# Second layer: queries formed head by head from unsplit float32 weights, routed in groups of two heads

**Profiler page.** One profiled execution on the slowest core, in us unless ns is written; L12 is line 12 of the kernel. 1 busy time (PEld: TensorE's weight loads), 2 busy tenths in 40 slices (PEclk: granted clock), 3 DMA queues, 4 the chain that ended last, 5 costly groups with the idle time before them and its releaser, 6 DMA issues. The chain is left out here.

```text
span 2014.0 us, 23287 instructions; the slowest of 8 cores (1951.2 to 2014.0 us)
## 1 busy us (share of the span) xinstructions
PE 1346.2 (67%) x9002; PEld 1257.3 (62%) x9002; DVE 1401.8 (70%) x2414; ACT 671.9 (33%) x868; POOL 662.8 (33%) x507
## 2 busy tenths in 40 slices
PE   6999999999977774899898988897774000000003
PEld 5996999999977774898898987665563000000002
DVE  3354357799868864666777756668856698777787
ACT  4233343444755651333333334435452000000002
POOL 0000002244334434133434312000100778777671
PEclk9888888999988987899999989999766555555556
DMA  6324345788688888899999994335151998999993
GB/s 209 105 84 146 126 145 191 258 258 268 198 269 273 283 272 287 281 326 318 315 329 317 307 320 168 96 127 197 74 207 65 306 316 289 328 331 335 327 334 137
DMA packets 127806, 479.20 MB, mean 238 GB/s; under 512 B 12880, under 2 KB 47312, under 8 KB 101840
## 3 DMA queue, kind: packets, MB, share of 16 engines
q1 hardware_dynamic: 66128, 242.80, 36.4%
q0 software_dynamic: 61568, 234.91, 35.0%
HBM read 443.59 MB, written 34.08 MB: 237 GB/s over the span
## 5 line engine op out<-in xcount | busy, mean ns | idle before, releaser
L264 DVE TENSOR_TENSOR w_lo<-raw,w_hi 128x2048 fp32r<-128x2048 f32 x141 | 324.7, 2303 | 198.6 <-ACT w_hi L256 165.1
L256 ACT ACTIVATE w_hi<-raw 128x2048 fp32r<-128x2048 f32 x141 | 269.3, 1911 | 258.3 <-DMA raw<-in_peer_v 153.1
L406 PE MATMUL acc_e<-ident,xn_e 128*128 128x128 f32 x32 | 6.9, 404 | 457.7 <-DVE xn_e L391 457.7
L288 PE MATMUL acc_pu<-h_hi_p,w_lo 128*128 128x256 f32 x1024 | 302.0, 295 | 0.0
L406 PEld LDWEIGHTS acc_e<-ident,xn_e 128*128 128x128 f32 x32 | 6.2, 218 | 459.0 <-DVE xn_e L391 459.0
L286 PE MATMUL y<-a_hi,w_hi 128*128 128x256 f32 x688 | 202.0, 294 | 49.1 <-DVE w_lo L264 29.8
L735 POOL DMA_INDIRECT far_expert_row<-in_peer_v,far_index x64 | 144.4, 2256 | 273.5 <-DVE x_rest L763 233.7
L286 PE MATMUL acc_pu<-h_hi_p,w_hi 128*128 128x256 f32 x688 | 205.8, 299 | 40.7 <-DVE w_lo L264 39.1
L1019 DVE SCALAR_TENSOR_TENSOR expert_row<-expert_row,h_rows 128x1024 f32<-128x1024 f32 x128 | 160.6, 1256 | 84.0 <-DMA expert_row<-in_peer_u_rows,expert_index 83.1
L288 PEld LDWEIGHTS acc_pu<-h_hi_p,w_lo 128*128 128x128 f32 x1024 | 211.0, 206 | 0.0
L287 PE MATMUL acc_pu<-h_lo_p,w_hi 128*128 128x256 f32 x688 | 202.7, 295 | 0.0
(11 more groups left out here) (421 smaller groups left out, 3701.0 us busy)
## 6 DMA issues: line engine op xcount, KB each, us to landing
raw<-in_peer_u SPq DMA_DIRECT2D x64, 1024.0 KB, 7.2
raw<-in_peer_v SPq DMA_DIRECT2D x64, 1024.0 KB, 20.2
raw<-in_peer_wq SPq DMA_DIRECT2D x16, 1024.0 KB, 6.3
expert_acts<-acts_ring POOLq DMA_DIRECT2D x64, 256.0 KB, 6.7
expert_gates<-sub POOLq DMA_DIRECT2D x8, 2048.0 KB, 15.9
sub<-expert_acts SPq DMA_DIRECT2D x15, 1024.0 KB, 19.8
a_gate<-expert_gates SPq DMA_DIRECT2D x15, 1024.0 KB, 29.3
raw<-in_a_w_in SPq DMA_DIRECT2D x12, 1024.0 KB, 5.1
```

Of the source, the lines that this page charges most:

```text
L256: act.activation(self.hi(k), self.raw[:, c % RAW, :], ACT.Copy).then_inc(self.hi_ready, 1)
L264: eng.tensor_tensor(self.lo(k), self.raw[:, c % RAW, :], self.hi(k).bitcast(F32), ALU.subtract).then_inc(self.lo_of[c][0], 1)
L288: return pe.matmul(out, llo, rhi, start=False, stop=last)
L406: last = pe.transpose(bank[k][:, m * P:(m + 1) * P], xn[:, at + m, k * P:(k + 1) * P], self.ident[:])
```

**Old kernel.**

| | before |
|---|---|
| time, median of 3 runs | 2021.06 us |
| time of the profiled execution | 2015.75 us |
| its span, slowest core (core 4) | 2014.0 us |
| spans of the 8 cores | 1951.2 to 2014.0 us |
| PE / DVE / ACT / POOL busy | 67% / 70% / 33% / 33% |
| DMA, whole span | 479.20 MB, 238 GB/s |

**Task.**

```python
q = (hf @ w_q).reshape(n_tok, PEER_HEADS, 2, PEER_HALF)           # 1024 -> 8 x 2 x 128
sub = jnp.einsum('thpc,hpkc->thpk', q, sub_keys)                  # 8 x 2 x 128 scores
top_s, top_i = lax.top_k(sub, 16)                                 # best 16 of each half
cand_s = top_s[:, :, 0, :, None] + top_s[:, :, 1, None, :]        # 16 x 16 sums
best_s, best_pos = lax.top_k(cand_s, 16)
expert_idx = take_along_axis(top_i[:,:,0]*128 + top_i[:,:,1], best_pos)
gates = jax.nn.softmax(best_s, axis=-1)
act = jnp.einsum('cd,ced->ce', xb, u[idx])                        # 128 gathered rows of u a token
y = jnp.einsum('ce,ced->cd', g * gelu(act), v[idx])               # 128 gathered rows of v a token
```

**Modification.** The second layer's query weights are stored so that one 1 MB chunk holds one head, as 16 blocks of 128 x 128. TensorE takes a chunk as float32 from the ring, without high and low part, as the stationary operand; 16 matmuls give the turned queries of a head. The normed rows too are kept whole: ScalarE and VectorE write four blocks each. The head before is scored half a head later, and ScalarE copies queries and scores to SBUF head by head. Routing goes in groups of two heads (`ROWS_GROUP = 2`), the product with the keys is done by VectorE, the first group is routed while later heads are formed, heads 2 and 3 before the first dot, and the rest in pieces between the dots of heads 0 to 5. The first chunk of the next product is split by `expert_rows` ahead of the dots. `lead=False` takes the split of the first query chunk out of the product before. `norm_parts`, `router` and `peer` take the new cases.

```diff
+ROWS_GROUP = 2
...
-    def expert_rows(self, layer, span, h_hi, h_lo, u_rows, v_rows, sub):
+    def expert_rows(self, layer, span, wq, u_rows, v_rows, next_src):
...
+            self.begin(PH, True, ctx, f"pq{layer}", whole=range(PH), used=(asked, 1))
...
+                @block.sync
+                def _(sp):
+                    sp.dma_start(keys[:], self.a["peer_keys"][layer]).then_inc(keys_sem.sem, 16)
+                    self.load_rest(sp, PH, wq)
+                    self.load_first(sp, PH, next_src)
...
                 def _(pool):
-                    look_up(pool, 0)
                     for n, (kind, s) in enumerate(order):
-                        if (kind, s) == ("u", 3 * TOPK):
-                            look_up(pool, 1)
...
+                    norm.roots(act)
+                    norm.highs(act)
+                    for k in range(PH):
+                        asked_to_sbuf(k)
+                        if k:
+                            scored_to_sbuf(k - 1)
+                        if k == 2:
+                            for half in range(2):
...
+                    scored_to_sbuf(PH - 1)
+                    self.split_hi(act, None, PH)
...
                     def index_rows(g):
+                        look_up(dve, g)
+                        pick(dve, g)
...
+                        if place == (0, 4):
+                            sums(dve, 1)
+                        if place == (0, 8):
+                            places(1)
+                        if place == (0, 12):
+                            index_rows(1)
+                        if place == (1, 4):
+                            unit(4)
+                        if place == (1, 12):
+                            unit(5)
...
+                        if place == (5, 6):
+                            index_rows(3)
+
+                    norm.rows(dve)
+                    norm.lows(dve)
+                    unit(0)
+                    unit(1)
+                    sums(dve, 0)
+                    places(0)
                     index_rows(0)
+                    unit(2)
+                    unit(3)
+                    self.split_lo(dve, PH)
                     dve.wait_ge(made.sem, made.base + 2)
-                    less_max(0)
-                    softmax(0)
...
+                    norm.turns(pe)
+                    for k in range(PH):
+                        self.chunk_split(pe, k)
+                        if k >= 2:
+                            pe.wait_ge(asked_out.sem, asked_out.base + k - 1)
+                        raw = self.raw[:, (self.chunks + k) % RAW, :]
+                        for half in range(2):
+                            for kk in range(DK):
+                                if k == 0 and half == 0:
+                                    norm.ready(pe, kk)
+                                w = slice((half * DK + kk) * P, (half * DK + kk + 1) * P)
+                                last = pe.matmul(asked_bank[k % 2][:, half * P:(half + 1) * P], raw[:, w], h[:, kk, :],
+                                                 start=kk == 0, stop=kk == DK - 1)
+                            if half:
+                                last.then_inc(asked.sem, 1)
+                            elif k:
+                                if k == 1:
+                                    pe.wait_ge(keys_sem.sem, keys_sem.base + 16)
+                                score(k - 1)
+                        if k in (1, 2):
+                            rows_of_h(k - 1)
+                    score(PH - 1)
...
-                self.product_rows("o", h_hi, h_lo, OWN, 4, a["b_w_o"], next_src, self.add_to_x(OWN), squares=True)
+                self.product_rows("o", h_hi, h_lo, OWN, 4, a["b_w_o"], next_src, self.add_to_x(OWN), squares=True, lead=False)
...
-        "peer_wq": np.stack([slices_turned(f(peer_w_q)[0]), slices_rows(f(peer_w_q)[1])]),
+        "peer_wq": np.stack([slices_turned(f(peer_w_q)[i]) for i in layers]),
```

More of the change, by code:

```diff
@@ L335, in rsqrt_steps, with norm_parts @@
         ch.link(dve, dve.tensor_tensor(y, y, t, ALU.mult))
-    def norm_parts(self, tag, gain, h_hi, h_lo, span, ctx, bank, xn=None, at=0, made=False, first=False, squared=False, junk=None):
+    def norm_parts(self, tag, gain, h_hi, h_lo, span, ctx, bank, xn=None, at=0, made=False, first=False, squared=False, junk=None, whole=False):
         sq = self.counter("norm_squares")
@@ L378, in highs @@
                     act.wait_ge(self.counter("gains_landed").sem, 16)
-                for k in range(DK):
+                for k in range(0, DK, 2 if whole else 1):
                     act.wait_ge(turned.sem, turned.base + k + 1)
@@ L395, in lows @@
                     dve.wait_ge(self.counter("gains_landed").sem, 16)
-                for k in range(DK):
+                for k in range(1, DK, 2) if whole else ():
+                    dve.wait_ge(turned.sem, turned.base + k + 1)
+                    dve.tensor_scalar(h_hi[:, k, 0:room], bank[k][:, 0:room], g[:, k:k + 1], None, ALU.mult).then_inc(lo_done.sem, 1)
+                for k in () if whole else range(DK):
                     dve.wait_ge(hi_done.sem, hi_done.base + k + 1)
@@ L410, in ready @@
             def ready(eng, k):
-                eng.wait_ge(lo_done.sem, lo_done.base + k + 1)
+                if whole:
+                    by = (hi_done, lo_done)[k % 2]
+                    eng.wait_ge(by.sem, by.base + k // 2 + 1)
+                else:
+                    eng.wait_ge(lo_done.sem, lo_done.base + k + 1)
             def close():
@@ L416, in close @@
                         s.base += c
-                for s in (turned, hi_done, lo_done):
-                    s.base += DK
+                turned.base += DK
+                for s in (hi_done, lo_done):
+                    s.base += DK // 2 if whole else DK
         return Norm
@@ L504, in product_turned, with product_rows @@
             self.end()
-    def product_rows(self, tag, h_hi, h_lo, span, total, src, next_src, finish=None, beside=None, heads=None, norm=None, squares=False):
+    def product_rows(self, tag, h_hi, h_lo, span, total, src, next_src, finish=None, beside=None, heads=None, norm=None, squares=False, lead=True):
         done = self.counter("rows_done")
@@ L518, in product_rows @@
             place = lambda k, m: order(k).index(m) + 1
-            self.begin(total, next_src is not None, ctx, tag, (3, 3) if span.by_rows else (2, 2), (), (done, n), bool(far))
+            self.begin(total, lead and next_src is not None, ctx, tag, (3, 3) if span.by_rows else (2, 2), (), (done, n), bool(far))
             far_made, far_first = self.counter("h_far_made"), self.counter("far_first_added")
@@ L665, in peer @@
         wq, u, v = a["peer_wq"][layer], a["peer_u"], a["peer_v"]
+        if span.by_rows:
+            self.expert_rows(layer, span, wq, a["peer_u_rows"], a["peer_v_rows"], next_src)
+            return
         with ExitStack() as kept, ExitStack() as ctx:
[L667 to L671, removed]
+            ring = self.tensor(f"acts_ring{layer}", [P, RING, PER_STORE * NEAR], ctx=kept)
+            far = self.far_tensors(kept)
+            sub = self.tensor(f"sub{layer}", [P, 2 * NKEY * GT], ctx=kept)
             h_hi = self.tensor(f"h_hi_p{layer}", [P, DK, span.width], F32R, ctx)
@@ L691, in scalar @@
                         pass
[L693 to L704, removed]
+                self.product_turned(f"pq{layer}", h_hi, h_lo, PH, wq, u, qT, span.width, lambda n: span.width, LoadKeys, norm)
+                self.sub_scores(qT, keys, keys_sem, sub, layer, span, (h_hi, h_lo, far))
             self.expert_acts(layer, h_hi, h_lo, u, sub, v, ring, far)
@@ L842, in sub_scores, with router @@
                     s.base += 2
-    def router(self, ctx, layer, sub, best, picks, located):
-        U = GROUP
+    def router(self, ctx, layer, sub, best, picks, located, U=GROUP):
         s2 = self.tensor(f"scores_less_8{layer}", [P, 4, NKEY], ctx=ctx)
@@ L873, in top16, with halves @@
                     marks[n] = ch.mark(step(*one_set))
-        def halves(dve, group, two):
+        def halves(dve, group, members):
             sets = []
-            for n in (2 * two, 2 * two + 1):
+            for n in members:
                 unit = group * U + n
@@ L933, in router @@
         return halves, sums, locate, look_up, pick, hot
-    def expert_rows(self, layer, span, h_hi, h_lo, u_rows, v_rows, sub):
+    def expert_rows(self, layer, span, wq, u_rows, v_rows, next_src):
         c, ch = self.counter, self.dve
-        units, groups = PH, PH // GROUP
-        per_group = GROUP * TOPK
+        U = ROWS_GROUP
+        units, groups = PH, PH // U
+        per_group = U * TOPK
         picked = PH * TOPK
@@ L951, in expert_rows @@
         located, added, turned, made = (c(n) for n in ("places_located", "rows_added", "own_rows_turned", "own_rows_made"))
+        keys_sem, asked, asked_out, scored, scored_out, lessened = (
```

(113 more changed lines are left out.)

8 lines of the change are left out of this document (3 added, 5 removed).

**After the run.** The edit saved 1.2% of the run time.

The changed kernel takes 1992.24 us (median of 4 runs, 1991.95 to 1995.56); the kernel before took 2020.5 us beside it. The ratio is 0.988, 95% interval 0.986 to 0.991: faster by 1.2%. The forecast was 1981 us, range 1967 to 2000. Some executions of every kernel run longer, with the cores of one die at a lower granted clock; they stand in the medians, and the ratios leave them out.

What follows compares the result with a forecast made beforehand. The gather was taken to bound the second part, its start setting the end. An earlier start of 42 us, less 6 for weight chunks, plus 5 for DMA share, gave 41 us net: about 1981 us, range 1967 to 2000.

Steps and rivals of the forecast that it cites:

- 42 for the start: Second layer's expert stage: first index at about 1518 us, so the gather begins 42 us earlier.
- 6 for weight chunks beside the gather: Expert stage: about two of five 1 MB chunks of the next product load beside the gather, costing 6 us.
- the last term: Routing beside the gather: of the 5 to 10 us lost before to lower DMA share, about 5 come back.
- the gather bounds the stage and its start sets the end: Second layer's 256 gathers of 512 KB: DMA engines full at 333 GB/s, 1.57 us a row, VectorE busy 37.4 in 50.
- a head takes 2.8 us: Forming queries on TensorE: 0.14 us a float32 matmul, about 2.8 us for 16 with scores and transposes.
- routing two heads takes about 9.5 us: VectorE before the first index: half the elements and no trip to GpSimd, estimated at 9.5 us.
- the dots begin 41 us earlier: Start of the dot products: about 1526 us, 41 us earlier, behind the split of the next weight chunk.
- The way by which it would have ended slower: Unsplit matmuls three times dearer, dots only 10 us earlier, DMA share 0.89 over 250 us: about 2035 us; chance 0.03.

**Why the prediction was right, and which step of it missed.**

The main cause of the gain: the gather of 256 expert rows, 512 KB each, keeps the DMA engines busy (share 0.96 in the mean) until the stage ends, and it starts 36 us earlier. In the mean of the eight cores the first gather is issued 28.7 us after the scaling of the normed rows instead of 64.6. The stage then takes what the DMA engines have to move, at their rate: 134.2 MB at 321 GB/s before, 418 us; 137.0 MB at 320 GB/s now, 428 us. So 25 of the 36 us are left at the end of the stage. In three variants of the changed kernel, with starts at 28, 38 and 42 us, it took 419, 415 and 420 us.

The forecast had 41 us for the stage: 42 for the start, less 6 for weight chunks beside the gather, plus 5 for a better DMA share. Measured are 36, less 9, less 2. The largest miss is the last term, and its main cause is that the first dot waits for a weight split that it does not need. With the split moved between the dots of the last head, the rate rose to 326 GB/s and the stage ended 9.8 us earlier. That is one profiled execution of each kernel.

- That the gather bounds the stage and its start sets the end: right, with one limit. It was read from a DMA share of 1.00 at 333 GB/s with VectorE at 37 us of 50. The limit is that weights which used to load before the gather now load beside it. When the gather was held until all queries were formed, it started 11.7 us later on core 5 and the stage ended 2.4 us later, with some 3 MB less to move beside it.
- That a head takes 2.8 us: wrong in size. The line of 32 matmuls in 4.53 us was read as 0.14 us a matmul. A float32 matmul of the program is two such records, so one costs 0.27 us at a granted clock of 0.81 and 0.22 us at 1.0, and a head takes 4.0 to 5.3 us. The count could have been taken from the program: eight heads times two halves are 16 scoring matmuls, and the line says 32. The Trainium skill, "FP8 and Floating Point Precision", section "TensorE Precision Notes", gives true FP32 four passes through the array; the trace agrees in cost: such a matmul of 128 columns takes 0.27 us, one of 512 columns with high and low part 0.26 us at the same clock. The index came 36 us earlier instead of 42.
- That routing two heads takes about 9.5 us after the second head's scores: right in size. On core 5 it was 10.8 us, from 1523.1 to 1533.9.
- That the dots begin 41 us earlier: wrong, and this is the step that cost most. They began 19 us earlier in the mean, 11 to 17 us earlier on cores 0 to 3. ScalarE makes the high part of the next product's first chunk only when the last head is scored, VectorE stands at the low part, and the slots of the ring are all asked for. The prediction named this split in front of the dots and gave it no price, as it had the last head done at about 1519 us. With the split moved the stage ended 14 us earlier on cores 0 to 3, where the DMA engines had run dry for 6 to 8 us. On cores 4 to 7 they had not run dry, and it ended 6 us earlier; 1.4 us of this are an earlier start, and the rest is open, within the spread from core to core.
- A term that the sum did not have: the work of TensorE breaks off (it halts) for 11 to 14 us in its seventh head on the four cores of one die, right after the gathers have begun. Alone it costs nothing (with the split moved, halted and unhalted cores ended at 447.1 and 447.2 us); with the split in front of the dots it leaves the DMA engines idle for 6 to 8 us and holds the ring for 14 to 17 us. When the gather was held until the queries were formed, no core halted.
- That 6 us go to the next product's weight chunks beside the gather: too small. 2.8 MB more were moved between first issue and stage end, which is 9 us.
- That 5 us come back from lost DMA share: right in size where the split does not interfere. The share beside the routing was 0.98 to 0.99 on core 5 instead of 0.89 to 0.95 on core 4 before, although six heads instead of four are routed in it. With the split moved the mean rate was 326 GB/s instead of 321, which is 7 us; in the changed kernel it was 320, and nothing was left of it. Small groups are part of it: with routing in groups of four and the gather starting after the last head the rate was 320 GB/s, with groups of two and a held gather 323, for the same bytes.
- Why 28 us in the medians, with 25 us in the stage: the slowest core is a different one from run to run. In the profiled executions the stage of the slowest core gained 32 us (487.3 to 455.2), but that core reached the stage 9 us later than the slowest core of before, which leaves the 24 us between 2014.0 and 1990.2. That core did not halt.
- The way by which it would have ended slower, VectorE overloaded with routing and the DMA share down to 0.89 for 250 us, did not come: it was busy 42 to 44 us of 50 in these stretches, in pieces of a few us, and the share held. (Its terms, 10 us gained and 27 lost, give 2038 us and not 2035.) One part of it did come: the dots started only 11 to 17 us earlier on four cores.

What stays open is why TensorE halts. On core 0 the records show its matmuls running on to 1527 us at a granted clock of 1.00, while the seventh head's queries are signalled only at 1536.5, when the granted clock stands at 0.50; whether the matmuls or only their signal were late is not shown. Late weights are an unlikely cause: the last chunk of the query weights was asked for at 1508.8 us, 12 us before the first gather, and such chunks landed within 6.4 us (median) on core 5. The Trainium skill, "Perfetto Trace Analysis", section "Tensor Engine Instruction (MATMUL, LD_WEIGHTS)", says that the end of a matmul in the profile is an estimate and the semaphore follows the write to PSUM; the trace agrees that the two can lie apart, by 11 us here. The Trainium skill, "Runtime: NRT & Kernel Launch", section "Instruction fetch mechanics", tells that engines fetch instructions in 16 KiB blocks through a DMA queue of their own, which would be one way for a gather to hold up TensorE. A 16 KB packet of an instruction queue moves 35 us after the scaling of the rows on core 0, which halted, and as late on core 6, which did not, so the trace does not decide it, and it was not tried.

**What to carry to other kernels.**

When a transfer that fills the DMA engines sets the end of a stage, its start is worth its full time only if nothing else needed the DMA engines in the time gained, and if the consumer is free to empty the ring from the first row on. So count the bytes between start and end, not only the time. And look at each instruction that stands in program order before the first consumer, and ask what it waits for. Here a preload for the next stage stood there, and the early start was partly lost behind it. Take the cost of an operation per operation of the program, not per record: divide the line's time by the count that the code gives.

**What the runs showed of the hardware.**

- A float32 matmul of 128 columns is two records; a back-to-back pair takes 0.27 us at a granted clock of 0.81 and 0.22 us at 1.0, about as much as a 512-column matmul with split operands.
- In the two kernels whose gathers start while TensorE works it halted, on all four cores of one die and on none of the other: for 11 to 14 us on cores 0 to 3 in the run of the changed kernel, for 20 us in all on cores 4 to 7 with the split moved, there on two cores in two pieces. None halted in the two kernels whose gather starts after TensorE is done, nor before the change. Each is one profiled execution, and why only one die halts is open.
- In 5 us on core 0 in which only gathers moved, the last of the first twelve among them, the DMA engines moved 418 GB/s, against 321 to 333 GB/s in stretches in which each new gather waits for a free slot. Why is not shown.
